# A hybrid decoder layer: modulation parts and sample rows reordered, pooled sums moved to TensorE

## The diff under test

The pooled sums: instead of adding shifted f32 rows on VectorE and multiplying the result once, the rows are kept in bf16 with 16 columns of history, and TensorE adds up one product for each shift, and one with the weights times minus the window. The first 15 rows of the prompt, with other divisors, go through small VectorE operations. The products of the parts of the modulation, the order of the output products and transposes, and the order of ScalarE's and VectorE's work are changed; sample rows stay in the buffer they were first loaded to, and their modulation rows get buffers of their own; the last FFN unit is done in halves.

```diff
             def Z(k, g):
                 N = seqs(k)[0]
-                pe.wait_ge(v_pz, 4 * k + g + 1)
...
-                pe.matmul(ps[:, 6 + g % 2, 0:N], lhsT=wpool_sb[:, g, :], rhs=pzin[:, g, 0:N], start=True, stop=True).then_inc(p_Z, 1)
+                w = 2 ** (g + 1)
+                need(g_wn, 4)
+                need(g_hp, 4 * k + g + 1)
+                pe.wait_ge(a_P, 4 * k + g + 1)
...
+                for t in range(w):
+                    pe.matmul(bank[:, 0:N], lhsT=wpool_sb[:, g, :], rhs=pool_rows(k, g, t), start=(t == 0), stop=False)
+                pe.matmul(bank[:, 0:N], lhsT=wpn[:, g, :], rhs=pool_rows(k, g, 0), start=False, stop=True).then_inc(p_Z, 1)
...
+            def pool_rows(k, g, shift):
+                if k < NPT:
+                    return pu[:, g, 16 - shift:16 - shift + TM]
+                return pu[:, g, 0:384].rearrange("p (s w) -> p s w", w=24)[:, :, 16 - shift:24 - shift]
...
+            def x1_rows(k, i):
+                return xn[:, 0, :] if k == NPT else xr[:, i % 2, :]
...
             # TensorE's order
             ada(0)
             bcast(0)
-            ada(1)
             for key in turns(-1):
                 T(key)
-            shift_in(0)
...
                     Q(k, 0)
                     Q(k, 1)
                     if k == 0:
+                        ada(1)
+                        shift_in(0)
+                    gates(k, 0)
+                    if k == 0:
                         shift_in(1)
-                    gates(k, 0)
...
                     if k == 0:
                         ada(2)
-                        bcast(2)
-                        ada(3)
-                        bcast(3)
                     if k == 1:
                         ada(5)
-                for i in range(4):
+                for i in (0, 1):
                     if has(k - 1, i):
                         W(k - 1, i)
                 if k < NT:
-                    first = [key for key in turns(k) if key[2] < 2]
-                    rest = [key for key in turns(k) if key[2] >= 2]
-                    for key in first:
-                        T(key)
                     for g in range(4):
                         Z(k, g)
-                    for key in rest:
+                for i in (2, 3):
+                    if has(k - 1, i):
+                        W(k - 1, i)
+                if k < NT:
+                    for key in turns(k):
                         T(key)
                 if k == 0:
+                    bcast(2)
+                    ada(3)
+                    bcast(3)
                     ada(4)
...
             # ScalarE's order
-                decay(k, 0)
-                decay(k, 1)
+                for q in range(4):
+                    decay(k, q)
                 sqW(k - 1, 0)
-                decay(k, 2)
-                decay(k, 3)
+                mult(k, 0)
                 sqW(k - 1, 1)
-                mult(k, 0)
+                mult(k, 1)
                 norm1(k + 1, 0)
-                mult(k, 1)
-                if k == 0:
-                    spread(2, G1)
-                    spread(3, SC2)
+                for g in range(4):
+                    evZ(k, g)
+                sqW(k - 1, 2)
+                norm2(k - 1, 0)
                 evT((1, k + 1, 0))
                 evT((1, k + 1, 1))
-                norm2(k - 1, 0)
+                sqW(k - 1, 3)
                 norm2(k - 1, 1)
-                sqW(k - 1, 2)
-                norm1(k + 1, 2)
-                sqW(k - 1, 3)
                 evT((2, k - 1, 0))
                 evT((2, k - 1, 1))
-                for g in range(4):
-                    evZ(k, g)
+                norm1(k + 1, 2)
                 norm2(k - 1, 2)
                 norm2(k - 1, 3)
...
             # VectorE's order
-                for g in range(4):
-                    pool_adds(k, g)
                 if k == 0:
-                    ev_ada(2)
-                    ev_ada(3)
+                    for g in range(4):
+                        pool_first(g)
+                for q in range(4):
+                    btA(k, q)
                 if k == 1:
                     ev_ada(5)
                 resid(k - 1, 0)
-                for q in range(4):
-                    btA(k, q)
-                resid(k - 1, 1)
                 btB(k, 0)
                 btB(k, 1)
                 scan(k, 0)
                 scan(k, 1)
+                resid(k - 1, 1)
                 n1(k + 1, 0)
                 n1(k + 1, 1)
                 btB(k, 2)
                 btB(k, 3)
-                n2(k - 1, 0)
-                n2(k - 1, 1)
                 scan(k, 2)
                 scan(k, 3)
+                n2(k - 1, 0)
                 resid(k - 1, 2)
+                n2(k - 1, 1)
                 resid(k - 1, 3)
                 for q in range(4):
                     mix(k, q)
+                if k == 0:
+                    ev_ada(2)
                 n1(k + 1, 2)
                 n1(k + 1, 3)
                 n2(k - 1, 2)
                 n2(k - 1, 3)
                 if k == 0:
+                    ev_ada(3)
                     ev_ada(4)
...
             # the loads
-                if not has(k, i):
+                if not has(k, i) or k == NPT:
                     return
...
             ada(0)
-            ada(1)
             wi = w_in_sb[:].rearrange("p c k n -> p (c k n)")
             g.dma_start(out=wi[:, 0:8192], in_=w_in[:, 0:8192]).then_inc(d_win[0], 16)
+            ada(1)
...
             ada(2)
+            ada(3)
             g.dma_start(out=w_out_sb[:].rearrange("p k n -> p (k n)"), in_=w_out).then_inc(d_wout, 16)
-            ada(3)
```

More of the change, by code:

```diff
@@ L153, in build_nc @@
         extc = at("extc", 175680, [128, 2, 516])
-        extp = at("extp", 179808, [128, 2, 528])
-        pAB = at("pAB", 184032, [128, 2, 528])
+        pu = at("pu", 179808, [128, 4, 544], BF16)
+        wpn = at("wpn", 184160, [128, 4, 128], BF16)
+        f15 = at("f15", 185184, [128, 4, 32])
+        t15 = at("t15", 185696, [128, 2, 32])
+        pz15 = at("pz15", 185952, [128, 4, 16], BF16)
         xr = at("xr", 188256, [128, 2, 1024])
@@ L167, in build_nc @@
         cst = at("cst", 128576, [128, NC_])
+        G1s = xn[:, 1, :]
+        SC2s = SC1
         x0b = at("x0b", 165440, [128, 2, 1024])
@@ L203, in build_nc @@
             sem("a_" + n) for n in ("ch", "silu", "bc", "be", "dv", "id", "P", "xc", "gg", "th", "a", "em", "rW", "r2", "r1", "T", "Z", "acc", "gelu", "rF")]
[L205 to L209, removed]
+        v_ch, v_init, v_oh, v_f15, v_dv, v_ada, v_bin, v_sb, v_n1, v_xc, v_pz, v_bt, v_hr, v_mix, v_rw, v_x1, v_n2, v_hw, v_hs, v_c, v_FS, v_F = [
+            sem("v_" + n) for n in ("ch", "init", "oh", "f15", "dv", "ada", "bin", "sb", "n1", "xc", "pz", "bt", "hr", "mix", "rw", "x1", "n2", "hw", "hs", "c", "FS", "F")]
+        g_hc, g_hp, g_tc, g_tp, g_wn, g_xcb, g_a2, g_hs, g_ms, g_f = [
+            sem("g_" + n) for n in ("hc", "hp", "tc", "tp", "wn", "xcb", "a2", "hs", "ms", "f")]
         def v_conv(q, k):
@@ L407, in gates @@
                 pe.wait_ge(g_xcb, 4 * k + q + 1)
-                need(v_bin, 2)
+                need(v_bin, 1)
                 need(a_th, 4 * k + q)
                 need(a_Z, 4 * k)
-                need(v_rw, sub(k - 2, 1) + 1)
+                if k == 1:
+                    need(a_bc, 3)
+                need(v_rw, sub(k - 2, 3) + 1)
                 for gate in range(2):
@@ L417, in Z @@
                 N = seqs(k)[0]
+                w = 2 ** (g + 1)
                 need(d_wpool, 16)
-                pe.wait_ge(v_pz, 4 * k + g + 1)
-                if k == 0:
[L421 to L425, removed]
-                pe.matmul(ps[:, 6 + g % 2, 0:N], lhsT=wpool_sb[:, g, :], rhs=pzin[:, g, 0:N], start=True, stop=True).then_inc(p_Z, 1)
+                need(g_wn, 4)
+                need(g_hp, 4 * k + g + 1)
+                pe.wait_ge(a_P, 4 * k + g + 1)
+                need(a_th, 4 * k + 4)
+                need(v_rw, sub(k - 2, 3) + 1)
+                need(a_Z, 4 * k + g - 1)
+                bank = ps[:, 6 + g % 2, :]
+                if k == 0:
+                    need(v_pz, g + 1)
+                    pe.matmul(bank[:, 0:15], lhsT=wpool_sb[:, g, :], rhs=pz15[:, g, 0:15], start=True, stop=True)
+                    lo = 15
+                    for t in range(w):
+                        pe.matmul(bank[:, lo:N], lhsT=wpool_sb[:, g, :], rhs=pu[:, g, 16 + lo - t:16 - t + N], start=(t == 0), stop=False)
+                    pe.matmul(bank[:, lo:N], lhsT=wpn[:, g, :], rhs=pu[:, g, 16 + lo:16 + N], start=False, stop=True).then_inc(p_Z, 1)
+                    return
+                for t in range(w):
+                    pe.matmul(bank[:, 0:N], lhsT=wpool_sb[:, g, :], rhs=pool_rows(k, g, t), start=(t == 0), stop=False)
+                pe.matmul(bank[:, 0:N], lhsT=wpn[:, g, :], rhs=pool_rows(k, g, 0), start=False, stop=True).then_inc(p_Z, 1)
             def W(k, i):
@@ L435, in W @@
```

(71 more changed lines are left out.)

159 lines of the change are left out of this document (74 added, 85 removed).

## The program it belongs to

```python
def _layer(x, c, ...):
    mod = silu(c) @ w_ada + b_ada
    sh1, sc1, ga1, sh2, sc2, ga2 = split(mod, 6)         # one row for each sequence
    h = _rms(x, g_pre1) * (1 + sc1) + sh1
    u = h @ w_in                                         # xb 512, gb 512, pb 512 columns
    xc, new_conv = _causal_dwconv(xb, conv_buf, w_conv, b_conv)
    hr, h_last = _rglru(xc, h0, w_a, b_a, w_i, b_i, lam) # gates, then a scan along time
    lru_out = hr * gelu(gb)
    pz, new_pool = _multiscale_pool(pb, pool_buf, pos0)  # group g: mean of the last 2,4,8,16 rows, minus the row
    pz = einsum('btgi,gij->btgj', pz, w_pool) * pool_scale
    m = concat([lru_out, pz]) @ w_out
    x = x + ga1 * _rms(m, g_post1)
    h2 = _rms(x, g_pre2) * (1 + sc2) + sh2
    up = h2 @ w_up                                       # 2 x 2816 columns
    upc, new_ffn = _causal_dwconv(up, ffn_buf, w_fconv, b_fconv)
    f = (gelu(upc[..., :D_FF]) * upc[..., D_FF:]) @ w_down
    x = x + ga2 * _rms(f, g_post2)
```

## Where the time went without the edit

| what | value |
|---|---|
| time, median of 3 runs | 940.73 us (940.66 to 942.44) |
| the profiled execution, its own time | 940.41 us |
| its span in the profile | 938.9 us |
| TensorE / VectorE / ScalarE / GpSimd busy | 756.0 / 563.8 / 480.9 / 217.1 us |
| busy in 238 to 308 us: TensorE, VectorE, ScalarE | 47.64 / 52.66 / 51.94 us |
| busy in 447 to 770 us: TensorE | 322.65 of 323 us |
| chain that ended last | TensorE 64%, DMA 13%, VectorE 11%, issue 6%, ScalarE 4% |

### Profiler output for the unedited kernel

The page is one execution under the profiler, slowest core; times in us unless marked ns, Lnnn a source line. Parts: engine busy times, 40 slices in busy tenths (PEclk is TensorE's granted clock), DMA queues, the critical chain, the costliest instruction groups (busy, mean ns, idle before and its releaser), DMA issues.

```text
span 938.9 us, 13391 instructions; the slowest of 8 cores (931.4 to 938.9 us)
## 1 busy us (share of the span) xinstructions
PE 756.0 (81%) x3924; PEld 362.5 (39%) x3924; DVE 563.8 (60%) x868; ACT 480.9 (51%) x894; POOL 217.1 (23%) x293
## 2 busy tenths in 40 slices
PE   0467464963973973847999999999999999999996
PEld 0143112421431432523545454544545444444442
DVE  0046143668498597675788888888888872322222
ACT  1246313747777766665566666666666651111111
POOL 1001211212131132211343434434344330000000
PEclk9969555995895995869899999999999999999998
DMA  9999745024214313068941212121221125232321
GB/s 187 177 186 169 131 59 131 1 92 138 87 46 135 117 45 114 24 160 226 166 91 25 46 23 46 23 46 26 43 38 31 32 55 195 89 135 90 125 101 67
DMA packets 24632, 87.26 MB, mean 93 GB/s; under 512 B 2128, under 2 KB 2524, under 8 KB 23792
## 3 DMA queue, kind: packets, MB, share of 16 engines
q0 software_dynamic: 10544, 35.52, 23.1%
q1 hardware_dynamic: 13644, 49.66, 15.6%
q10 hardware_dynamic: 372, 1.22, 0.4%
HBM read 102.39 MB, written 19.53 MB: 130 GB/s over the span
## 4 chain that ended last, share of the span: by engine, by line
PE 64%; DMA 13%; DVE 11%; issue 6%; ACT 4%; another core or an unknown queue 1%; DVEq 1%; POOL 0%; ACTq 0%; POOLq 0%; SPq 0%
PE ps L502 34%; PE ps L517 17%; DMA sb_stage<-w_ada 9%; PE ps L400 5%; DVE sb_pAB L925 3%; PE ps L355 2%; PE ps L468 2%; DVE sb_rt L1008 1%; DMA sb_xr<-xs 1%; DVE sb_xc L986 1%; DMA sb_xn<-xp 1%; DMA x1scr<-sb_xr 1%; PE ps L353 1%; PE ps L442 1%
## 5 line engine op out<-in xcount | busy, mean ns | idle before, releaser
L502 PE MATMUL ps<-sb_h2T,sb_wu 128*128 128x512 bf16 (+1 forms) x1760 | 336.3, 354 | 6.1 <-ACT sb_h2T L632 6.1
L502 PEld LDWEIGHTS ps<-sb_h2T,sb_wu 128*128 128x128 bf16 x1760 | 166.7, 98 | 174.9 <-issue 6.5
L748 ACT ACTIVATE sb_acc<-ps,sb_beff,sb_vecs 128x510 f32<-128x510 f32 x176 | 134.4, 778 | 78.8 <-PE ps L502 76.3
L1046 DVE SCALAR_TENSOR_TENSOR sb_acc<-ps,sb_vecs,sb_acc 128x510 f32<-128x510 f32 (+1 forms) x220 | 143.0, 667 | 48.3 <-ACT sb_acc L748 48.1
L1219 POOL TENSOR_TENSOR sb_fT<-sb_acc 128x510 bf16<-128x510 f32 (+1 forms) x110 | 122.4, 1114 | 199.0 <-ACT sb_acc L752 143.8
L1050 DVE SCALAR_TENSOR_TENSOR sb_acc<-ps,sb_vecs,sb_acc 128x510 f32<-128x510 f32 (+1 forms) x220 | 136.4, 662 | 0.0
L517 PE MATMUL ps<-sb_wdA,sb_fT 128*128 128x512 bf16 x612 | 134.9, 379 | 0.0
L1062 DVE SCALAR_TENSOR_TENSOR sb_rt<-ps,sb_stats,sb_G 128x1024 f32<-128x1024 f32 x17 | 21.8, 1283 | 117.5 <-ACT sb_stats L582 117.5
L468 PE MATMUL ps<-sb_identb,sb_hb 128*128 128x128 bf16 x272 | 34.0, 303 | 72.0 <-DVE sb_hb L1022 36.9
L517 PEld LDWEIGHTS ps<-sb_wdA,sb_fT 128*128 128x128 bf16 x612 | 59.9, 98 | 72.2
L759 ACT ACTIVATE sb_rt<-ps 128x1024 f32<-128x1024 f32 x17 | 17.4, 1024 | 129.9 <-PE ps L517 129.9
(11 more groups left out here) (124 smaller groups left out, 815.5 us busy)
## 6 DMA issues: line engine op xcount, KB each, us to landing
sb_stage<-w_ada POOLq DMA_DIRECT2D x6, 2048.0 KB, 38.4
sb_wu<-w_up POOLq DMA_DIRECT2D x22, 512.0 KB, 5.3
x1scr<-sb_xr SPq DMA_DIRECT2D x17, 512.0 KB, 2.6
sb_x1l<-x1scr SPq DMA_DIRECT2D x17, 512.0 KB, 4.0
sb_xr<-xp SPq DMA_DIRECT2D x16, 512.0 KB, 5.2
yp<-sb_x1l SPq DMA_DIRECT2D x16, 512.0 KB, 2.9
sb_xn<-xp SPq DMA_DIRECT2D x13, 512.0 KB, 4.6
sb_wdA<-w_down POOLq DMA_DIRECT2D x1, 4608.0 KB, 33.2
```

The costliest lines, as they stand in the source:

```text
L502: ins = pe.matmul(ps[:, 2 * (n % 4) + h, 0:N], lhsT=wu[:, j % 4, kk, h, :], rhs=h2T[:, kk, c0:c0 + N], start=(kk == 0), stop=(kk == 7))
L748: act.activation(out=u_acc(n, h), in_=u_ps(n, h, 0), func=AF.Identity, scale=v_ffn(h, j, 2), bias=bias).then_inc(a_acc, 1)
L1046: c[h] = ch.inc(v.scalar_tensor_tensor(out=a, in0=u_ps(n, h, 1), scalar=v_ffn(h, j, 1), in1=a, op0=ALU.mult, op1=ALU.add))
```

## Timing with the edit

The edit cost 3.9% of the run time.

The changed kernel takes 978.16 us (median of 4 runs, 977.16 to 982.92) against 941.59 us for the kernel before, measured again beside it. The ratio is 1.0391 with a 95% interval of 1.0367 to 1.0415: 36.6 us slower, where 28 us less was forecast. Some executions of the kernels ran in a slower state, one die at a lower granted clock; they are left out of every median and ratio here.

The account below looks back on a forecast made before the run. First half, to about 447 us: a chain through all engines, none full; second half: bound by TensorE. Gains of 5 + 4 + 10 + 8 + 1 = 28 us off 940.7 gave 912 us, range 896 to 928.

Parts of the forecast that it names:

- About 5 us gained in each of tiles 2 and 3, 4 us in tile 1: In prompt tiles, taking the pooled sums (12.5 us of chain) from VectorE gains about 5, 5 and 4 us net.
- 30 more products cost 7.3 us, in a stage with room for them: In a prompt tile 34 TensorE products instead of 4 add 7.3 us; busy 47.6 of 70 us, it can hold them.
- ScalarE's new order gives back more than half: In prompt tiles ScalarE's evictions of pooled products precede squares of the third and fourth output tile, giving back more than half.
- 5 us of gain in tile 0: Tile 0: VectorE's 26.01 us modulation wait leaves its path; 18 us of modulation products move behind transposes; 5 us gained.
- The sample rows win perhaps 8 us: End of mixer: sample rows skip a spill (10.24 us) and reload (11.53 us); perhaps 8 of 22 us won.
- Splitting the last unit gives about 1 us: End of the TensorE-bound second half: splitting its last unit gains about 1 us.
- The strongest way to the other side: Prompt tiles: products twice as long at lower clock, ScalarE's queue holding output tiles, 18 us modulation unhidden; 948 us; slower 0.07.

## Review

### Why the prediction was wrong

The forecast was 912 us, the kernel took 978.2. The main cause of the measured 36.6 us is in the orders of the in-order engines. Two moves are as large as the whole net loss: the second norm of row blocks 0 and 1 was put late, and the modulation products were put between tiles 0 and 1. With the norm moved forward alone the kernel took 956.3 us, 21.8 less. With the modulation of tile 0 put back alone it took 962.5, 15.7 less. With both it took 941.2 us, no different from the kernel before (ratio 1.0003, 0.9986 to 1.0019), though the pooled products, the other orders and the new place of the sample rows were all kept. The moved sums are a third cost, of 12 to 16 us: alone, in the old orders, they made the kernel 12.4 us slower, and cutting 26 of the 34 products of a prompt tile took 16.1 us off the kernel with both moves. It does not show in the net loss, because the rest of the new order gave about as much back.

- **About 5 us gained in each of tiles 2 and 3, 4 us in tile 1.** Each of the three became 5.7 to 6.2 us longer. The failed step was to take VectorE's pooled additions (about 12.5 us on the chain) as time that goes away. With the products put into the kernel before and no order changed, VectorE stood idle 11.09 us in the same place, for statistics of the first output block. In tile 2 of the kernel before these were ready 4.2 us before VectorE came to them, so no more could be won there. A chain followed back through a busy engine does not say that the next releaser is early: it was close behind. Even with most products cut and both moves made, tiles 1 to 3 together were only 6.9 us shorter than before, where the forecast had 14 with all products.
- **30 more products cost 7.3 us, in a stage with room for them.** The size was near: with both moves made, the third and fourth groups held the third output block back by 8.4 us, and by 1.7 us when cut short. That the stage had room for them was the wrong reading. TensorE was 48 us busy of 70 but its idle time was elsewhere. Cutting the products took 16.1 us off the kernel, so their time stood in the path.
- **ScalarE's new order gives back more than half.** The right place was named, and the wait behind it was not. What stood behind the evictions was the second norm, and behind the norm the release of the row buffers. One wait of an addition for prompt rows, 2.6 us, became eight waits, 30.6 us in all. Leaving those reloads out, with the norm as late as before, took 22.9 us off. That is the price of the late norm.
- **5 us of gain in tile 0.** Tile 1 began 6.8 us later. The forecast let VectorE's 26.01 us wait leave the path and set 18 us of modulation products against it without working out the sum. Up to the last transpose the changed kernel was 10.5 us ahead of the one before. The wait had room for those products; behind the transposes nothing hid them, 18.2 us in the trace, and the lead was gone. Nor did the wait leave VectorE's path: at the end of the stage it stood 12.74 us for the next rows' statistics and 15.91 us for the fourth part. Put back, with the changed order of the loads kept, the stage of tile 0 took 95.8 us in place of 110.1, though its last transpose came 3 us later.
- **The sample rows win perhaps 8 us.** They won nothing that shows. In the kernel before, a spill of 10.24 us and a reload of 11.53 us were on the chain, yet TensorE ran up-projections without a gap until 439.1 us, waited 1.55 us for the sample rows to transpose, and then 6.09 us for their transpose to be copied out. In the changed kernel the first wait is gone and the second is 6.10 us: the copy stands behind FFN work in ScalarE's queue. The sample tile became 12.8 us longer, and most of that is the open reloads, the longest of all (8.98 us before the third block's addition): with the reloads left out it was 73.5 us. With the norm forward it was 75.2 us, still 2.4 longer than before, and 4.6 longer than with the pooled products in the old orders (70.6). So the new place of the sample rows, with the new order around it, gave nothing; which of the two costs there was not run.
- **Splitting the last unit gives about 1 us.** The FFN stage was 0.9 us shorter. The size was right: it was 489.9 to 490.7 us in every kernel with the split and 491.5 and 491.6 us in the two without, though the split was not run alone.
- **The strongest way to the other side** named the ScalarE queue, the lower clock and the unhidden 18 us, and put the end at 948 us. Its direction and the last of its three terms were right, and the first in part: the eight products of the third group took 3.57 us, the sixteen of the fourth 4.52. It lacked the reloads, and 21.8 us with them. The chance of 0.90 for faster was far too high for a change in which most of the gain was argued from one engine's release.

That both moves together bring the kernel back to the time of before and not below it has a measured part: the 16.1 us of TensorE's time that cutting the products took out of the path. What stood against it is the rest of the new order. Products with the old orders took 953.4 us, with the new orders and both moves 941.2, so the rest is worth about 12 us, with the new load order and the sample rows in it. By the stages it lies at the front: start and tile 0 together took 151.3 us against 166.1, where with the old orders TensorE stood 15.36 us for the fourth modulation part, a wait that is gone with the new load order. Tiles 1 to 3 are 1.4 us shorter, the sample tile 4.6 us longer. The parts of this rest were not run one by one.

### What to carry to other kernels

In a chain that changes engines every few microseconds, removing one engine's work shows the next wait, which may be nearly as long (11.09 us for 12.5 here); ask when each of the other inputs arrives before the gain is counted. Before something is put later in an in-order queue, list what it releases: here a norm released a row buffer, the buffer a load, the load an addition, and two norms moved back cost 21.8 us. And a wait for a slow transfer is a place in which other work is free, so moving that work out of it can cost nearly its full length (15.7 us for 18.2 us of work here).

### What the runs showed that was not expected

The first products behind a wait of TensorE cost about twice their time. In tile 2 of the changed kernel TensorE stood 7.51 us for an eviction, and the six products behind it took 0.45 us each, where four output products further on took 1.03 us:

```profile
289.77 2.72 PE L450 MATMUL ps<-sb_pu,sb_wpool_sb 128*128 128x512 bf16 x6 [7.51 <-ACT sb_mixZ L748]
...
298.95 1.03 PE L468 MATMUL ps<-sb_w_out_sb,sb_mixZ 128*128 128x512 bf16 x4
```

The windows of that stretch, with the columns of the window further up (behind the five busy times the granted clock, the DMA share and GB/s):

```profile
289.80:294.00 4.20, 3.98 (x10) 1.41 (x12) 4.20 (x6) 0.54 (x2) 0.00 (x0) 0.50 0.73 209
294.00:298.30 4.30, 4.30 (x18) 1.81 (x17) 1.22 (x2) 0.55 (x1) 2.03 (x7) 0.85 0.52 162
298.30:305.00 6.70, 6.65 (x32) 3.04 (x32) 0.00 (x0) 3.50 (x8) 0.20 (x1) 1.00 0.00 0
```

The granted clock is 0.50 (1.2 GHz) behind the wait and 1.00 (2.4 GHz) from 298.3 us on. The Trainium skill, page TensorE: Matmul & The Clock Gate, section "What's actually happening", lists these two states, with 1.2 GHz after idling; the trace agrees, if the 0.85 between them is read as a stretch with both.

Two single effects on one long chain, 21.8 and 15.7 us, added up to within a microsecond (37.5 against 37.0 for both together). They act mostly in different tiles.
